# Ten expert-weight slots in turn, and an eleventh chunk staged in the accumulator's place

### What is the reference?

```python
def hierarchical_moe(x, ...):                 # 4 groups x 8 experts, D_EXPERT 512, top-2 in the top group
    xn = rmsnorm(x, g_ffn).reshape(bsz * L, D_MODEL)
    ...                                       # router: combine weight of each token for each expert
    for g in range(N_EXPERT_GROUPS):
        h = silu(einsum('nd,edf->nef', xn, w_gate[g])) * einsum('nd,edf->nef', xn, w_up[g])
        out = out + einsum('nef,efd->nd', h * combine[:, g, :, None], w_down[g])
    return x + out
```

### Which lines change?

The slots are given out in a new order: ten in turn for chunks 0 to 9 and again for 10 to 19, and then four of them for 20 to 23. Loads 10 to 19 wait for the chunk ten before them; loads 20 to 23 wait for chunks 14 to 17; the next round's 0 to 3 follow without a wait, its 4 to 7 wait for chunks 20 to 23, and its 8 and 9 follow. Ahead of the first round chunks 0 to 9 are loaded, and then chunk 10 goes into the place of the accumulator. When chunk 10 has landed and chunk 0 is used, ScalarE copies it into slot 9 in two halves, and fills the accumulator afterwards. SyncE's first load in the first round is that of chunk 11, after chunk 1. Chunk 23, no longer in slot 8, is loaded in two halves as before.

```diff
--- before.py
+++ after.py
@@ -54,12 +54,11 @@
 EARLY = 5
 CPR = 24
 CREDIT = 8
-SLOT = [4, 5, 7, 6, 1, 0, 3, 2, 4, 5, 7, 6, 9, 8, 1, 0, 4, 5, 7, 6, 3, 2, 9, 8]
 HALVES = 8
-FIRST = (12, 13)
-REFILL = [(0, 8), (1, 9), (2, 10), (3, 11), (None, 12), (None, 13), (4, 14), (5, 15), (8, 16), (9, 17), (10, 18), (11, 19),
-          (None, 20), (None, 21), (12, 22), (13, 23)]
-AHEAD = [(16, 0), (17, 1), (18, 2), (19, 3), (None, 4), (None, 5), (20, 6), (21, 7)]
+SLOT = [9, 4, 5, 7, 6, 1, 0, 3, 2, HALVES] * 2 + [6, 1, 0, 3]
+AT_ONCE = 10
+REFILL = [(c - AT_ONCE, c) for c in range(AT_ONCE, 20)] + [(14, 20), (15, 21), (16, 22), (17, 23)]
+AHEAD = [(None, c) for c in range(4)] + [(20, 4), (21, 5), (22, 6), (23, 7), (None, 8), (None, 9)]
 SP_STEPS = (0, 6, 7, 8, 14, 15, 16, 22, 23)
 
 
@@ -300,6 +299,7 @@
         assert at <= 17424, at
 
         acc2 = view(trunk, CHUNK, 2, D)
+        stage = view(trunk, CHUNK, CHUNK)
         xgT = view(trunk, CHUNK + 3 * D, KT, P)
         P01 = trunk[:, CHUNK + 3 * D + KT * P:].rearrange("p (t e c) -> p t e c", t=3, e=EPR)
         P01f = view(trunk, CHUNK + 3 * D + KT * P, 3, P)
@@ -372,6 +372,7 @@
         g_ready, g_taken, half0_full = sem("g_ready"), sem("g_taken"), sem("half0_full")
         first_turned, first_taken = sem("first_turned"), sem("first_taken")
         even_turned, even_taken = sem("even_turned"), sem("even_taken")
+        stage_in, stage_out = sem("stage_in"), sem("stage_out")
         y_final, ya_final, fin_ready, fin_sq, y_zero = (
             sem("y_final"), sem("ya_final"), sem("fin_ready"), sem("fin_sq"), sem("y_zero"))
 
@@ -385,7 +386,7 @@
 
         def expert_full(c):
 
-            return sum(32 if k == FIRST[1] else 16 for k in range(c + 1) if SLOT[k] == SLOT[c])
+            return sum(32 if SLOT[k] == HALVES else 16 for k in range(c + 1) if SLOT[k] == SLOT[c])
 
         def slot_fills(c):
 
@@ -501,18 +502,21 @@
 
                 sp.dma_start(hcol[:, k % HRING:k % HRING + 2, :], x_cols[:, k:k + 2, :]).then_inc(xcol_in[k // 2 % 2], 16)
 
-            def half_load(c, jj, round_of):
-
-                sp.dma_start(nine_halves[jj].rearrange("p (o n) -> p o n", o=1),
-                             chunk_v[:, c, round_of, jj * (CHUNK // 2):(jj + 1) * (CHUNK // 2)]).then_inc(
-                                 half_full if c == CPR - 1 and jj else full[HALVES], 16)
+            def half_of(c, jj, round_of, signal):
+
+                cols = slice(jj * (CHUNK // 2), (jj + 1) * (CHUNK // 2))
+                into = nine_halves[jj] if SLOT[c] == HALVES else e_slot[SLOT[c]][:, cols]
+                sp.dma_start(into.rearrange("p (o n) -> p o n", o=1), chunk_v[:, c, round_of, cols]).then_inc(signal, 16)
 
             def expert_load(c, round_of):
 
                 s = SLOT[c]
                 if s == HALVES:
-                    half_load(c, 0, round_of)
-                    half_load(c, 1, round_of)
+                    half_of(c, 0, round_of, full[s])
+                    half_of(c, 1, round_of, full[s])
+                elif c == CPR - 1:
+                    half_of(c, 0, round_of, full[s])
+                    half_of(c, 1, round_of, half_full)
                 else:
                     sp.dma_start(e_slot[s].rearrange("p (o n) -> p o n", o=1), chunk_v[:, c, round_of, :]).then_inc(full[s], 16)
 
@@ -523,7 +527,7 @@
                     sp.dma_start(wr, router_cols).then_inc(router_in, 16)
                     sp.dma_start(lgb[:, 0:NG], row(b_rg[0], P)).then_inc(router_in, 16)
                     sp.dma_start(lgb[:, NG:36], row(b_re[0].rearrange("g e -> (g e)"), P)).then_inc(router_in, 16)
-                    expert_load(FIRST[0], slice(0, 1))
+                    expert_load(0, slice(0, 1))
                 if n == N_OUT - 4:
                     residual(0)
                     residual(2)
@@ -539,32 +543,29 @@
                         sp.wait_ge(x_zero, 1)
                         sp.dma_start(g_row, g_final.rearrange("(o n) -> o n", o=1)).then_inc(gfin_in, 16)
                     if 3 <= k < 3 + 2 * EARLY and k % 2:
-                        expert_load(k // 2 - 1, slice(0, 1))
+                        expert_load(k // 2, slice(0, 1))
 
             sp.wait_ge(aux_ready, A_O + KT - 4)
             sp.wait_ge(lg_ready, KT // 2 - 2)
             residual(KT - 2)
-            for half, signal in ((0, half0_full), (1, full[SLOT[EARLY]])):
+            for half, signal in ((0, half0_full), (1, full[SLOT[6]])):
                 sp.wait_ge(*lo_after(N_OUT + 14 + half))
-                cols = slice(half * (CHUNK // 2), (half + 1) * (CHUNK // 2))
-                sp.dma_start(e_slot[SLOT[EARLY]][:, cols].rearrange("p (o n) -> p o n", o=1),
-                             chunk_v[:, EARLY, slice(0, 1), cols]).then_inc(signal, 16)
-            for c in (1, 2):
-                sp.wait_ge(z_ready, Z_END + c - 2)
-                expert_load(EARLY + c, slice(0, 1))
-            half_load(FIRST[1], 0, slice(0, 1))
+                half_of(6, half, slice(0, 1), signal)
+            for c in (7, 8):
+                sp.wait_ge(z_ready, Z_END + c - 8)
+                expert_load(c, slice(0, 1))
+            half_of(9, 0, slice(0, 1), full[HALVES])
             sp.wait_ge(aux_ready, A_LT + 1)
-            half_load(FIRST[1], 1, slice(0, 1))
+            half_of(9, 1, slice(0, 1), full[HALVES])
+            sp.dma_start(stage.rearrange("p (o n) -> p o n", o=1), chunk_v[:, AT_ONCE, slice(0, 1), :]).then_inc(stage_in, 16)
             sp.wait_ge(rows_last, 1)
             sp.dma_start(x[S0:S0 + TS, 2, :], x[0:TS, 2, :]).then_inc(acc2_in, 16)
             sp.wait_ge(np_ready, 1)
             npass = sp.value_load(npass_i[0:1, 0:1], min_val=1, max_val=9)
 
-            def refill(loads, base, of_round, skip=()):
+            def refill(loads, base, of_round):
 
                 for p, c in loads:
-                    if c in skip:
-                        continue
                     if p is not None:
                         sp.wait_ge(e_used, base + (p + 1))
                     if c in SP_STEPS:
@@ -572,7 +573,7 @@
                     expert_load(c, of_round)
 
             with sp.Fori(0, npass) as k:
-                refill(REFILL, k * (ROUNDS * CPR) + CREDIT, slice(0, 1), FIRST)
+                refill(REFILL[1:], k * (ROUNDS * CPR) + CREDIT, slice(0, 1))
                 refill(AHEAD, k * (ROUNDS * CPR) + CREDIT, slice(1, 2))
                 with sp.Fori(1, ROUNDS - 1) as r:
                     refill(REFILL, k * (ROUNDS * CPR) + r * CPR + CREDIT, bass.ds(r, 1))
@@ -580,9 +581,7 @@
                 refill(REFILL, k * (ROUNDS * CPR) + ((ROUNDS - 1) * CPR + CREDIT), slice(ROUNDS - 1, ROUNDS))
                 with sp.If(k < npass - 1):
                     refill(AHEAD, k * (ROUNDS * CPR) + ((ROUNDS - 1) * CPR + CREDIT), slice(0, 1))
-                    sp.wait_ge(e_used, k * (ROUNDS * CPR) + (ROUNDS * CPR + CREDIT))
-                    expert_load(FIRST[0], slice(0, 1))
-                    expert_load(FIRST[1], slice(0, 1))
+                    refill(REFILL[:1], k * (ROUNDS * CPR) + (ROUNDS * CPR + CREDIT), slice(0, 1))
                 sp.nop()
             for i in range(4):
                 t, cols = i // 2, slice(i % 2 * 1024, (i % 2 + 1) * 1024)
@@ -867,6 +866,14 @@
             act.wait_ge(z_ready, Z_END)
             act.wait_ge(lg_exp_in, 2)
             nc.scalar.activation(r1[5], r1[5], ACT.Exp).then_inc(lg_exp, 1)
+            act.wait_ge(stage_in, 16)
+            act.wait_ge(e_used, CREDIT + 1)
+            into = e_slot[SLOT[AT_ONCE]]
+            for half in range(2):
+                cols = slice(half * (CHUNK // 2), (half + 1) * (CHUNK // 2))
+                nc.scalar.activation(into[:, cols], stage[:, cols], ACT.Copy).then_inc(stage_out, 1)
+            act.wait_ge(stage_out, 2)
+            act.sem_inc(full[SLOT[AT_ONCE]], 16)
             for t in range(2):
                 nc.scalar.activation(acc2[:, t, :], x[:, t, :], ACT.Copy).then_inc(acc_ready, 1)
             act.wait_ge(np_ready, 1)
```

### What did one profiled run look like?

The page is one execution under the profiler, slowest core; times in us unless marked ns, Lnnn a source line. Parts: engine busy times, 40 slices in busy tenths (PEclk is TensorE's granted clock), DMA queues, the critical chain, the costliest instruction groups (busy, mean ns, idle before and its releaser), DMA issues.

```text
span 1622.5 us, 24588 instructions
## 1 busy us (share of the span) xinstructions
PE 1420.8 (88%) x10019; PEld 934.7 (58%) x10019; DVE 563.1 (35%) x924; ACT 408.3 (25%) x684; POOL 13.6 (1%) x30
## 2 busy tenths in 40 slices
PE   7999999999999999999977777867878967968966
PEld 7999999999999999953322322322312412412411
DVE  5647765554455555442111111112111111111204
ACT  6454344333333344320201101002002002002003
POOL 0000000000000010000000000000000000000000
PEclk9999999999999999999989989889979889989889
DMA  8777445545545659689999999999999999999997
GB/s 334 282 290 260 153 170 184 181 157 201 184 180 181 254 218 354 234 357 380 426 425 429 429 428 427 428 428 427 430 427 428 428 429 427 428 427 428 429 428 319
DMA packets 54318, 544.69 MB, mean 336 GB/s; under 512 B 7137, under 2 KB 7137, under 8 KB 12905
## 3 DMA queue, kind: packets, MB, share of 16 engines
q1 hardware_dynamic: 54130, 544.04, 82.8%
q10 hardware_dynamic: 144, 0.03, 0.0%
HBM read 540.30 MB, written 3.68 MB: 335 GB/s over the span
## 4 chain that ended last, share of the span: by engine, by line
PE 53%; DMA 43%; DVE 1%; ACT 1%; SPq 1%; issue 0%; DVEq 0%; ACTq 0%
DMA side<-in_expert_chunks 19%; DMA trunk<-in_expert_chunks 15%; PE bank L1466 13%; PE bank L1467 13%; PE bank L1468 13%; DMA ring<-in_expert_chunks 8%; PE bank L1858 6%; PE bank L1744 3%; PE bank L1861 2%; DMA ring<-in_dense_units 1%; PE bank L1779 1%; SPq L517 1%; PE bank L1628 0%; DMA trunk<-in_mem_cols 0%; PE bank L1798 0%
## 5 line engine op out<-in xcount | busy, mean ns | idle before, releaser
L938 DVE TENSOR_TENSOR w_lo<-ring,w_hi 128x1024 fp32r<-128x1024 f32 x220 | 259.8, 1222 | 223.2 <-ACT w_hi L671 222.7
L1466 PE MATMUL bank<-xn_hi,w_hi 128*128 128x264 f32 x1120 | 319.2, 285 | 0.0
L1467 PE MATMUL bank<-xn_lo,w_hi 128*128 128x264 f32 x1120 | 317.6, 284 | 0.0
L1468 PE MATMUL bank<-xn_hi,w_lo 128*128 128x264 f32 x1120 | 317.4, 283 | 0.0
L671 ACT ACTIVATE w_hi<-ring 128x1024 fp32r<-128x1024 f32 x220 | 221.0, 1052 | 367.0 <-PE bank L1468 334.9
L1466 PEld LDWEIGHTS bank<-xn_hi,w_hi 128*128 128x128 f32 x1120 | 211.0, 188 | 1.1 <-issue 1.0
L1467 PEld LDWEIGHTS bank<-xn_lo,w_hi 128*128 128x128 f32 x1120 | 211.2, 189 | 0.1
L1468 PEld LDWEIGHTS bank<-xn_hi,w_lo 128*128 128x128 f32 x1120 | 210.0, 188 | 0.0
L1858 PE MATMUL bank<-side,trunk 128*32 128x512 f32 x832 | 124.4, 722 | 58.9 <-DMA side<-in_expert_chunks 57.5
L1744 PEld LDWEIGHTS bank<-trunk,x_all 128*128 128x128 f32 (+1 forms) x672 | 96.7, 198 | 76.5 <-issue 57.8
L883 ACT ACTIVATE side<-bank 128x512 f32<-128x512 f32 x32 | 19.1, 597 | 442.5 <-PE bank L1861 442.5
(11 more groups left out here) (310 smaller groups left out, 1720.1 us busy)
## 6 DMA issues: line engine op xcount, KB each, us to landing
side<-in_expert_chunks SPq DMA_DIRECT2D x72, 2048.0 KB, 35.7
ring<-in_expert_chunks SPq DMA_DIRECT2D x63, 2048.0 KB, 43.8
ring<-in_dense_units SPq DMA_DIRECT2D x109, 1024.0 KB, 4.8
trunk<-in_expert_chunks SPq DMA_DIRECT2D x24, 2048.0 KB, 36.0
spare<-in_expert_chunks SPq DMA_DIRECT2D x16, 2048.0 KB, 41.3
trunk<-in_expert_chunks SPq DMA_DIRECT2D x16, 1024.0 KB, 43.1
side<-in_expert_chunks SPq DMA_DIRECT2D x16, 1024.0 KB, 44.2
x_all<-in_k_cols SPq DMA_DIRECT2D x8, 512.0 KB, 8.0
```

The costliest lines, as they stand in the source:

```text
L938: V.tensor_tensor(w_lo[n % 2][:, js, :], raw[n % 2][:, js, :], w_hi[n % 2][:, js, :], ALU.subtract).then_inc(lo_done, 1)
L1466: mm(ps[:, 0:n], w_hi[b][:, j, :], x_hi[:, j, :], start=j == k0, stop=False)
L1467: mm(ps[:, 0:n], w_hi[b][:, j, :], x_lo[:, j, :], start=False, stop=False)
L1468: ins = mm(ps[:, 0:n], w_lo[b][:, j, :], x_hi[:, j, :], start=False, stop=j == k1 - 1)
```

### How fast was the old version?

| | before |
|---|---|
| time, median of 3 | 1624.74 us |
| profiled execution | 1624.23 us, its span 1622.5 us |
| busy PE / DVE / ACT | 88% / 35% / 25% of the span |
| chain that ended last | PE 53%, DMA 43% |
| HBM read | 540.30 MB |
| data moved in the expert rounds | 424 to 430 GB/s in most of the 40 slices |
| data moved in slices 649-690, 690-730, 730-771 us | 234, 357, 380 GB/s |
| expert chunk of 2048 KB, median from issue to landing | 35.7 us (side), 43.8 us (ring) |

### Faster or slower?

New time over old: 0.9972, so close to no change.

The changed kernel took 1620.4 us (median of 9 runs; before 1624.68 us in the same comparison). The ratio is 0.9972, 95% interval 0.9964 to 0.9981, so it is faster by 4.5 us (0.0028 x 1624.68), within 3.1 to 5.8. One of the nine runs took 4215.49 us and is left out of the ratio as disturbed. The profiled execution took 1620.27 us, its span 1618.5 us.

The account below looks back on a forecast made before the run. The prediction took the DMA engines, at 428 GB/s in the expert rounds, as the bound. Savings of 0.2 us (first hole) and 0.6 + 3.9 us (second hole) sum to 4.7: 1624.7 - 4.7 = 1620.0 us, range 1617.8 to 1622.3.

Parts of the forecast that it names:

- the seam: Start of the expert rounds, about 700 to 750 us, where loads pause twice; forecast to lose 4.7 us less.
- the first hole: Gap in the load stream at 705 to 710 us, before the loop's first load; 4.2 us lost, forecast 4.0 after.

### Why was the prediction right?

**The bound.** The forecast took the stream of expert chunks for the limit in the rounds: 428 GB/s without a pause from 850 to 1600 us, so that only what it loses in the seam moves the end. All six traces (of the kernel before, the changed one and four variants) bear this out. They show 427 or 428 GB/s there, and the end follows the bytes moved before 750 us. The changed kernel moved 2.28 MB more than the kernel before by then, and its last chunk was multiplied 4.0 us earlier; a changed kernel in which loads 16 to 19 of the first round wait as late as before moved 17.08 MB by 750 us against 17.13 before, and took 1625.4 us against 1625.38.

**The main cause: the hole at 739 to 744.5 us is closed.** In the old order nothing was loaded between chunk 15's load, released by chunk 5, and that of chunk 16, which waited for chunk 8 and went out at 742.51 us. The queue had run dry by then: 735 to 740 us moved 375 GB/s and 740 to 745 us moved 92, a loss of 0.6 + 3.9 = 4.5 us. In the new order chunks 6 and 7 release loads too, and the two windows moved 437 and 429 GB/s. With the new order alone, without the eleventh chunk, the kernel took 1620.6 us, ratio 0.9972, the same as with both parts. With loads 16 to 19 held back again in the first round alone, and all else as changed, it took 1625.4 us, ratio 1.0002. So these waits in the first of eight rounds are worth the whole gain of 4.5 us.

**The eleventh chunk brings next to nothing, as forecast.** The forecast gave it 0.2 us, since it fills 4.9 us of the first hole but the first load of the loop then waits 4.7 us longer, for chunk 1 instead of chunk 0. In the new order the bytes make it 0.4 us (19.41 MB from 700 to 750 us with it, 19.22 without). The load did go out at 712.39 us instead of 707.80, 4.6 us later. The first hole only moved: 705 to 710 us went from 66 to 372 GB/s and 710 to 715 us from 397 to 87. With the staged chunk alone in the old order the kernel took 1625.93 us, ratio 0.9999; there any gain would be lost again, as the same 16 chunks precede the wait for chunk 8 with or without it. A chunk in an extra place is 4.9 us of work done early, but its copy takes the slot that chunk 0 set free, and so takes the next load's place. The DMA engines do not wait themselves: in windows of 0.5 us they moved 33 GB/s or less from 709.5 to 713.0 us, and 229 from 713.0 to 713.5, right behind the load at 712.39 us. The Trainium skill, DMA: Bandwidth & Descriptors, section "Anatomy of one DMA — SWDGE (gpsimd) path", says that DMA engines do not wait on semaphores, and that any wait happens on the issuing sequencer before dispatch. The trace agrees for these loads, which SyncE issues: from 709.5 us no more than 33 GB/s moved until its wait ended at 712.39 us. The same page, section "Latency and other measured facts", gives about 0.6 us to the first byte of such a load; the trace agrees if it is counted from the end of the issuing instruction, 712.39 + 0.34 = 712.73 us, since in windows of 0.1 us the first bytes move from 713.3 us. From that instruction's start it is 0.9 us.

**The copies cost nothing.** ScalarE copied from 710.60 us in 3.71 us and filled the accumulator in another 3.71 us; its next work but for a table load of 1.28 us came at 739.92 us, and the copied chunk was multiplied at 743.76 us.

**The risk that did not come: a shallower order.** The forecast named as the strongest way to a slower kernel that loads 20 to 23 are released with only five chunks outstanding instead of seven or more, which could open a hole in each round. None opened: the changed kernel moved at least 400 GB/s in every window of 5 us from 750 to 1600 us. With only three outstanding when these four loads are released in rounds 1 to 7 the kernel took 1619.99 us, ratio 0.9969, and still moved 427 GB/s. Three chunks are 14.7 us of data. Where the lower clock was looked at, TensorE lagged by less than that: in the changed kernel's round at 1021 us the granted clock was 0.50 (1.2 GHz) from 1025 to 1033.5 us, the first chunk's 16 matmuls took 3.64 us and the 12 behind them 3.82 us, for 1.92 and 2.18 us at full clock. TensorE was furthest behind the stream at the third chunk, 3.9 us (1035.21 - 1021.54 = 13.7 us, for 2 x 4.9 = 9.8), and two chunks later 2.0 us.

**The size.** 4.7 us were forecast and 4.5 us measured (3.1 to 5.8), 1620.0 against 1620.4 us. That it came so close is in part luck, since two small terms were off and cancelled in part. The seam gained 5.3 us, not 4.7: the first hole gave back 0.8 us, not 0.2. Over 700 to 720 us the stream lost 5.4 us before and 4.6 after. The new order without the eleventh chunk lost 5.0 us there, so about half of the 0.8 came with the order alone; why is not shown. The forecast counted for before only the 4.2 us of 705 to 710 us, and left out 0.3 us at 700 to 705 us (403 GB/s) and the slow restart, 0.4 and 0.5 us in 710 to 720 us (397 and 383 GB/s). And the forecast took the later rate as unchanged, while all four traces with the new order of slots (the changed kernel and the variants without the eleventh chunk, with the late waits of the first round, and with later releases in rounds 1 to 7) show a mean of 427.4 to 427.6 GB/s from 750 to 1600 us, and the two with the old order 427.8. That is about 0.1%, or 0.5 to 0.9 us given back. The new order loads three chunks of a round in halves where the old one loads two (55470 packets for 54318), which may be the reason; no run tried that alone, so it stays open.

### What carries over to other kernels?

When a stream of loads is the bound, look for windows in which it runs dry, and read off the load that ended each gap which use it waited for; a release order that skips two chunks in the first round cost 4.5 us here, though the number of slots was the same. A load ahead is worth something only if the load behind it does not start later by as much: ask which event frees the place of the next one. In the bound stretch, more than three chunks of 2.10 MB outstanding when four loads of each round were released bought nothing, so here slots can be paired for the start rather than for depth. And where two holes follow each other, a later wait can take back what the first one gives: count how many loads can go out before it.

### What was unexpected of the hardware?

The granted clock can fall for a few us at a spot that sets a release, and in a stream with a gap that shows in full. In the profile of the kernel with the staged chunk alone, TensorE had been busy without a break since 715 us at a granted clock of 1.00 (2.4 GHz) when it fell, to a mean of 0.66 from 735 to 740 us, a mix of the two levels of 2.4 and 1.2 GHz (it was 0.50, 1.2 GHz, from 735.5 to 738.5 us). The timeline of TensorE there, the scatter and the chunk after it:

```profile
735.08 4.66 PE L1792 MATMUL bank<-side 128*128 128x512 f32 x6
739.67 1.92 PE L1871 MATMUL bank<-ring,trunk 128*32 128x512 f32 x16
```

and the same two in the changed kernel:

```profile
735.03 2.97 PE L1786 MATMUL bank<-side 128*128 128x512 f32 x6
737.93 1.92 PE L1865 MATMUL bank<-ring,trunk 128*32 128x512 f32 x16
```

The six matmuls took 4.66 us for 2.97, chunk 7 was done 1.7 us later than there, and the load that waited for chunk 8 went out at 744.11 us for 742.51 before. The stream lost it: 16.41 MB from 700 to 750 us against 17.13 MB before, or 1.7 us, and its last chunk was multiplied at 1610.91 us for 1609.18. The eleven runs of that kernel took 1624.24 to 1626.99 us and the kernel before spread as widely (1624.39 to 1627.69); one profile does not show whether such falls are behind the spread. What the same delay would do in the changed order is not shown, as no profile caught it there. An estimate: its stream restarts at 713.3 us, and the six chunks 11 to 16 last 29.4 us at 4.9 us each, until 742.7; the load behind them, released by chunk 7, went out at 739.91 us, would go out at 741.6 and would bring its first bytes 0.9 us later, at 742.5. That leaves 0.2 us, so the delay would be just hidden.
